# Products of ones with themselves on TensorE where the build-time order sees it idle

**Trace summary.** One profiled execution on the slowest core, in us unless ns is written; L12 is line 12 of the kernel. 1 busy time (PEld: TensorE's weight loads), 2 busy tenths in 40 slices (PEclk: granted clock), 3 DMA queues, 4 the chain that ended last, 5 costly groups with the idle time before them and its releaser, 6 DMA issues.

```text
span 1761.4 us, 25726 instructions; the slowest of 8 cores (1756.0 to 1761.4 us)
## 1 busy us (share of the span) xinstructions
PE 1670.6 (95%) x8556; PEld 763.5 (43%) x8556; DVE 770.4 (44%) x1249; ACT 622.7 (35%) x1042; POOL 168.1 (10%) x316
## 2 busy tenths in 40 slices
PE   5999999999979898899999999799999999999996
PEld 2444444444434444444444444344434444444444
DVE  4414223222655576664555445654542332232246
ACT  4310110111535665666575575523331011101133
POOL 3100101100003333200000000000010000000000
PEclk9999999999999999999999999899999999999999
DMA  8520427320240001032122212552032132222104
GB/s 231 78 36 13 66 37 120 60 36 13 96 126 7 13 7 19 1 55 46 34 34 39 46 31 46 144 131 36 1 54 49 25 54 36 37 42 45 23 37 156
DMA packets 29600, 95.17 MB, mean 54 GB/s; under 512 B 3232, under 2 KB 5408, under 8 KB 26912
## 3 DMA queue, kind: packets, MB, share of 16 engines
q0 software_dynamic: 23472, 65.19, 21.9%
q1 hardware_dynamic: 6000, 28.34, 4.5%
HBM read 133.52 MB, written 16.78 MB: 85 GB/s over the span
## 4 chain that ended last, share of the span: by engine, by line
PE 85%; ACT 5%; issue 3%; DVE 3%; DMA 2%; POOL 1%; DVEq 0%; ACTq 0%; POOLq 0%
PE bank L336 84%; DMA s_hT<-xT 1%; ACT s_fin L342 1%; ACT s_lnv L342 1%; PE bank L339 1%; ACT s_sq L342 1%; ACT s_T L342 1%; POOL s_Sb L351 1%; DVE s_tmp L345 1%; ACT L342 1%; DVE s_hT L348 0%; DVE s_xnT L348 0%; DVE s_S L348 0%; ACT s_vT L342 0%; DVE s_T L644 0%
## 5 line engine op out<-in xcount | busy, mean ns | idle before, releaser
L336 PE MATMUL bank<-s_xnT,s_wgu 128*128 128x512 bf16 x2816 | 619.2, 381 | 5.2 <-DVE s_xnT L348 4.6
L336 PEld LDWEIGHTS bank<-s_xnT,s_wgu 128*128 128x128 bf16 x2816 | 276.0, 98 | 343.1 <-issue 15.7
L342 ACT ACTIVATE s_sg<-bank 128x512 f32<-128x512 f32 x176 | 105.1, 597 | 657.6 <-PE bank L336 654.6
L345 DVE TENSOR_TENSOR s_actT<-s_sg,bank 128x512 bf16<-128x512 f32 x176 | 120.8, 687 | 456.8 <-PE bank L336 456.8
L336 PE MATMUL bank<-s_actT,s_wd 128*128 128x512 bf16 (+1 forms) x1472 | 314.9, 370 | 0.0
L336 PE MATMUL bank<-s_xnT,s_watt 128*128 128x512 bf16 x1152 | 284.1, 383 | 13.5 <-ACT s_qR L342 4.6
L348 DVE SCALAR_TENSOR_TENSOR s_hT<-bank,s_hT 128x512 f32<-128x512 f32 (+1 forms) x232 | 156.0, 673 | 198.6 <-PE bank L336 198.3
L336 PEld LDWEIGHTS bank<-s_actT,s_wd 128*128 128x128 bf16 x1472 | 142.9, 98 | 153.6 <-issue 0.7
L336 PEld LDWEIGHTS bank<-s_xnT,s_watt 128*128 128x128 bf16 x1152 | 104.9, 98 | 136.5 <-issue 30.9
L336 PE MATMUL bank<-s_xnT,s_wm 128*128 128x512 bf16 x512 | 127.3, 383 | 6.7 <-ACT s_sA L342 6.0
L345 DVE TENSOR_TENSOR s_tmp<-bank,s_bias 128x512 f32<-128x512 f32 (+1 forms) x200 | 104.5, 553 | 55.9 <-PE bank L336 40.2
(11 more groups left out here) (87 smaller groups left out, 1163.7 us busy)
## 6 DMA issues: line engine op xcount, KB each, us to landing
s_wgu<-wgu POOLq DMA_DIRECT2D x44, 512.0 KB, 5.3
s_wd<-wd POOLq DMA_DIRECT2D x44, 256.0 KB, 10.4
s_watt<-watt POOLq DMA_DIRECT2D x36, 256.0 KB, 3.9
hsp<-s_hT SPq DMA_DIRECT2D x4, 2048.0 KB, 6.4
s_hT<-hsp SPq DMA_DIRECT2D x4, 2048.0 KB, 25.3
s_hT<-xT POOLq DMA_DIRECT2D x6, 1024.0 KB, 27.2
outT<-s_hT SPq DMA_DIRECT2D x6, 1024.0 KB, 3.9
s_whg<-whg POOLq DMA_DIRECT2D x8, 512.0 KB, 20.2
```

Source lines behind the costliest of these rows:

```text
L336: P.op("pe", lambda h: h.matmul(out, lhsT=lhsT, rhs=rhs, start=start, stop=stop, skip_group_check=skip), reads, writes, mm_ns(n))
L342: P.op("act", lambda h: h.activation(out=out, in_=in_, func=func, **kw), reads, writes, act_ns(n), TABLES.get(func))
L345: P.op(eng, lambda h: h.tensor_tensor(out=out, in0=in0, in1=in1, op=op), reads, writes, ns)
```

**Starting point.**

| what | value |
|---|---|
| median time, 3 runs | 1764.04 us (1762.62 to 2040.31) |
| profiled execution | 1762.94 us; span of the slowest core 1761.4 us |
| TensorE (PE) busy | 1670.6 us, 95% of the span, 8556 matmuls |
| VectorE (DVE) busy | 770.4 us, 44% |
| ScalarE (ACT) busy | 622.7 us, 35% |
| GpSimd (POOL) busy | 168.1 us, 10% |
| mean granted clock of TensorE | 0.987 to 0.988 on all cores |
| chain that ended last | PE 85%, ACT 5%, issue 3%, DVE 3%, DMA 2% |

**Task.**

```python
h = x + 0.5 * swiglu_1(rmsnorm(x))            # d_ff 2816: silu(a) * b, then down
u = rmsnorm(h)
hg, qkv, gates = split(u @ w_in)
y_A = hgrn2(hg)                               # gated recurrence, chunks of 64, 4 heads, state 128 x 128
y_B = dilated_attention(qkv)                  # (window, dilation) = (128,1), (512,4), (2048,16), 8 heads each
h = h + (sigmoid(g_A) * (y_A @ W_A) + sigmoid(g_B) * (y_B @ W_B)) @ w_out
h = h + 0.5 * swiglu_2(rmsnorm(h))
out = rmsnorm(h)
```

**Modification.**

`commit` gets one more step. Before it appends a TensorE instruction whose estimated start is over 500 ns behind the end of the last one, it appends products of the constant `ones_bf` (128x128, bf16) with itself, one for each 75 ns of the gap less 200 ns, if a product is set (`idle_mm`) and the last use of its bank is over by the estimate. The estimated clock of TensorE isn't moved by them, so the order of everything else stays. The product is set in three places and cleared in three: set with bank 4 after the setup, until the first group of the first feed-forward block is through; with bank 5 when the attention's load stage begins (after `norm1_done`), until the units of the first attention round open; with bank 3 when the units of round 10 of 0 to 11 are through, until the second merge part sees its first `yb_` event.

```diff
@@ class Prog, __init__ @@
+        self.idle_mm = None
@@ commit @@
             start = max(self.clk[eng], self.ready(o))
+            if eng == "pe" and self.idle_mm is not None and start - self.clk["pe"] > 500.0:
+                fn, tok = self.idle_mm
+                if max(tok.tw, tok.tr) <= self.clk["pe"]:
+                    for i in range(int((start - self.clk["pe"] - 200.0) / 75.0)):
+                        waits = self._waits("pe", [], [tok])
+                        tok.w, tok.r = ("E", "pe", len(self.ops["pe"])), {}
+                        self.ops["pe"].append(dict(waits=waits, fn=fn, kind="c"))
@@ ffn_stream, behind the gate and up products of a group @@
+                P.idle_mm = None
                 if gi < 2:
@@ at_load @@
             at["w_t"], at["b_t"] = w_t, b_t
+            idle_mm(5)
@@ at_proj, at its end @@
                 P.events.add("proj_%d" % k)
+            yield "units_10"
+            idle_mm(3)
@@ build_program @@
+        def idle_mm(b):
+            out = banks[b][:, 0:128]
+            P.idle_mm = (lambda h: h.matmul(out, lhsT=ones_bf[:], rhs=ones_bf[:], start=True, stop=True, skip_group_check=False), bt[b])
         setup()
         P.commit(P.chunk)
+        P.clk["pe"] = ones_t.tw
+        P.ops["pe"].append(dict(waits=[ones_t.w], fn=None, kind="w"))
+        P.needed["dve"].add(ones_t.w[2])
+        idle_mm(4)
```

**Estimate beforehand.** The prediction took TensorE, busy 95% of the span, to bound nearly all of the kernel. From 1764 us it took 2 (middle) and 0.75 (end of attention) and added 0.5 (delay): 1761.5 us, range 1755 to 1768.

**Outcome.** Run time stayed within half a per cent, down by 0.26%.

| | before | after |
|---|---|---|
| median time | 1763.83 us (19 runs) | 1760.06 us (19 runs) |
| ratio | | 0.9974, 95% interval 0.9964 to 0.9984 |
| profiled execution, slowest core | 1761.4 us | 1757.6 us |
| matmuls on TensorE | 8556 | 8925 |
| half-clock time per core, 480 to 560 us | 6.0 us | 2.6 us |

The kernel became 3.8 us faster by the medians, 4.6 us by the ratio, whose interval allows 2.8 to 6.3 us. Some executions of every kernel here were disturbed and longer; the ratios leave them out (for the run that fills the end of attention alone, four of twelve are left), and where they pull a median the text gives the ratio. The half-clock times are means over the eight cores, added up from the clock records of the traces.

The account below looks back on a forecast made before the run.

Parts of the forecast that it names:

- The bound of the gain: Whole kernel: fillers act only where TensorE is idle in the build-time order, winning at most the time lost to the half clock.
- The start: First stretch: TensorE runs slowly, but the load of x, 25.73 us, is the path; gain counted as nothing.
- The middle: Around 585 to 610 us, recurrence and first attention projection: two slices at lowered clock, about 2.5 us to win, 2 counted.
- The end of attention: 2.4 us lost in 31 matmuls, but the 6.0 us tanh wait stays mostly unfilled; 0.5 to 1 us gain counted.
- The delay by products that outlast the waits: In the filled gaps: fillers follow the build-time clock, and real work stands behind those outlasting the real wait; 0.5 us lost.
- the strongest way to be slower: First norms, last attention units: build-time gaps too long, or fillers at half speed; some 14 waits 0.5 us late, about 1771 us.
- The sum: Whole kernel: 1764 - 2 - 0.75 + 0.5, about 1761.5 us.

**Why the prediction was right, and which terms were mis-sized.**

**The main cause.** The kernel went from 1763.83 to 1760.06 us (ratio 0.9974, interval 0.9964 to 0.9984), and most of it comes from the products put into the middle of the kernel, where the recurrence and the first attention projection share TensorE. With those 138 products alone the kernel took 1760.72 us against 1763.81 us (ratio 0.9984, interval 0.9974 to 0.9994). They keep the granted clock at 2.4 GHz: between 570 and 620 us each core had spent 7.3 us (mean) at 1.2 GHz, and with them none of the eight cores spent any, and each gained 1.0 to 3.9 us from 576 to 616 us. With a quarter of the products in the same gaps the half clock came back, 6.0 us per core, and the kernel took 1762.52 us (ratio 0.9993, interval 0.9983 to 1.0003). Over all executions in these ratios the mean granted clock says the same: 0.9874 before, 0.9898 with the middle alone, 0.9879 with the quarter. So it is the clock, not the presence of instructions in the queue.

**The bound of the gain: right.** The prediction said that work put into gaps can win no more than what the half clock costs, and that TensorE is at full clock nearly everywhere. That holds: from 70 to 490 us both kernels run at 1.00, and from 60 to 480 us the cores moved by 0.1 us (median).

**The start, counted as nothing: right.** The first full clock came at 6.0 us (mean of the cores) instead of 23.9 us, and with the products of the start alone the kernel took 1763.34 us against 1763.81 us (ratio 1.0006, interval 0.9988 to 1.0024). The reason given, that the load of x is the path there, fits (the DMA engines are busy nearly all the time from 5 to 40 us in both kernels) but isn't shown: on another core of the kernel before, the chain that ended last holds 9.76 us of that load, not the 25.73 us that the prediction read, and runs through TensorE and ScalarE after it. A gain of about 0.1% is not excluded, since the single traces with these products were 1.0 and 1.7 us ahead at 60 us, but with a spread over the cores larger than that.

**The middle, counted as 2 us: right in kind, somewhat low in size.** Alone it gave 2.8 us by the ratio, 3.1 us by the medians; the interval, 1.1 to 4.6 us, does not exclude the 2. From 576 to 616 us the cores gained 2.7 us (median) with the whole change, 2.6 us with the middle alone. One reason stands in the trace of before. The half clock of the profiled core went on in the slice from 590 to 595 us, which the sum left out:

```profile
590.00:595.00 5.00, 5.00 (x30) 0.82 0.00 0
```

Three slices, 0.84, 0.82 and 0.66, make 6.8 us at half clock on that core, not the 5.0 us that were counted, and other cores had 3.4 to 10.2 us. Products also stand between 505 and 560 us, where the prediction had not looked, and the half-clock time per core from 480 to 560 us was 2.1 us with the middle alone, against 6.0 us before; but with only the end of attention filled, and no product there, it was 3.4 us, so what they are worth in that stretch stays open. Part is given back: from 616 to 1080 us the changed kernel loses 1.5 us (median of the cores). There it has 6.4 us per core at half clock between 690 and 810 us, against 3.4 us before. The core that had no such stretch before and two after lost 2.8 us there; that this is the whole loss, and that it comes from the change, is argued, not shown.

The Trainium skill, "TensorE: Matmul & The Clock Gate", section "Terms", prices a throttled stretch at its length times one minus the granted rate; the 7.3 us between 570 and 620 us would then be worth 3.6 us, an estimate by that page. The traces show 2.7 us gained from 576 to 616 us, less than the rule gives, and on no core as much as half of its half-clock time. Why it is less stays open. It is hardly that TensorE waits at the half clock: on the profiled core it waited 2.42 us just ahead of the first half-clock stretch and then worked nearly throughout both, as two stretches and the first work of the first one show (before the change):

```profile
588.40:591.80 3.40, 3.40 (x19) 0.50 0.00 0
605.40:608.90 3.50, 3.04 (x18) 0.51 0.64 77
```

```profile
588.39 1.86 PE L336 MATMUL bank<-s_xnT,s_watt 128*128 128x512 bf16 x4 [2.42 <-ACT s_vT L342]
```

**The end of attention, counted as 0.5 to 1 us: wrong, it gave nothing.** The prediction held that the product was armed up to the first event of the attention's results. In truth it was never armed where gaps are: the last attention round opens right after it is set, and the opening of a round clears it. The changed trace has no product after 602.6 us, the wait for the gate's tanh is 6.0 us before and after, and the half-clock time there is 17.5 us before and 17.1 us after. The reason that the prediction gave for counting so little was wrong as well: it put the longest wait, 6.0 us, behind the first event of the attention's results. In the trace of before the wait ends at 1123.00 us, and the first matmuls that read those results (`s_yatt`), which that event releases, stand behind it, at 1129.62 us:

```profile
1123.00 3.57 PE L336 MATMUL bank<-s_xnT,s_wm 128*128 128x512 bf16 x8 [5.97 <-ACT s_sA L342]
1126.37 1.68 PE L336 MATMUL bank<-s_y_hg,s_wm 128*128 128x512 bf16 x4
1127.89 1.89 PE L336 MATMUL bank<-s_xnT,s_wm 128*128 128x512 bf16 x8
1129.62 1.03 PE L336 MATMUL bank<-s_yatt,s_wm 128*128 128x512 bf16 x4
```

So the event could not have kept the wait empty; the opening of the round did. Armed through these gaps, with 167 products and nothing elsewhere, the same idea made the kernel 2.5 us faster (ratio 0.9986, interval 0.9973 to 0.9998), with no half clock on any core from 1080 to 1140 us and 2.1 us gained there (median of the cores). The 2.4 us that the prediction read out of the matmuls behind the wait was about the right price of something the change did not do.

**The delay by products that outlast the waits, counted as 0.5 us, and the strongest way to be slower (some 14 waits ending late, 1771 us): not seen in the time.** The build-time count allows 75 ns for a product. In the changed trace 52 of them in a row take 2.90 us, 56 ns each, so at the full clock they end early: with the end of attention filled, 1.9 us of the 6.0 us wait was still left. Only at the half clock are they longer than counted, 7 in 0.74 us, 106 ns each, and that is at the start, where the chain that ended last runs through them and some may have held up real work; filled alone, the start cost nothing that can be measured. The Trainium skill's page "TensorE: Matmul & The Clock Gate", section "Part 1: The HAM clock gate (the "warmup" mystery)", gives 55.6 and 106.7 ns for back-to-back matmuls of 128 columns at the two clocks; this trace agrees.

**The sum: near, in part by luck.** The terms add up to 1761.75 us, given as 1761.5 us; measured were 1760.06 us. The 0.75 us of the end that never came and the 0.5 us of delay that wasn't seen nearly cancel, so the miss is that of the middle and of what the start may have given. The stated range, 1755 to 1768 us, also holds the time before the change, so that the time fell into it is a weak test of the mechanism; the runs with single parts are the test. By the medians start and middle alone give 0.5 and 3.1 us, together 3.6 us of the measured 3.8 us. By the ratios they give -1.1 and 2.8 us of 4.6 us. The intervals (-4.2 to 2.1 us for the start, 1.1 to 4.6 us for the middle, 2.8 to 6.3 us for both) allow that the parts add up, but do not show it.

**What to carry to other kernels.**

Read the granted clock slice by slice and on every core, and price a fall by how long TensorE stood on the path at the lower level; not every fall is worth something: at the start the full clock came 18 us earlier and the time went from 1763.81 to 1763.34 us, within the noise. Where a fall comes and goes between executions, as from 480 to 560 us here (6.0 us per core before, 3.4 us in a run without a product there), don't credit its absence to the change from one trace. Products that keep the engine at work were cheap here (17 us more of TensorE's busy time, and a shorter kernel); a quarter of them was not enough. After arming such a thing, look in the trace for the first and last instruction of it: one of the three places here did nothing, and the total time did not tell.

**What the runs showed of the hardware that was not expected.**

The clock column starts at 1.00 although the engine is not at full speed: before the change 11 matmuls took 4.78 us between 20 and 25 us, 434 ns each, in a stretch marked 1.00. The first clock record of each core lies at 23.1 to 25.2 us before and at 5.4 to 6.8 us after the change; what the column shows ahead of the first record is not a reading. There the duration per matmul is the better clock.

In the profiled executions, holding the clock in one place went with a change in another: between 690 and 810 us, where no instruction had been added or moved in the order, the half-clock time per core was 5.1 us with the middle alone filled and 6.4 us with the whole change, against 3.4 us before and 3.4 to 3.8 us in the three runs where the middle was not filled or filled to a quarter. These are one execution of eight cores each, and single cores differ by more, so a link is suggested, not shown.
